# Two query projection tiles held in SBUF, with a gather ring of 13 rows instead of 15

## The chip, the core and the metric

The kernel runs on one core of a Trainium2 chip (trn2). The metric is the device time of one execution in microseconds, lower is better. All arithmetic is in float32. Engines are named as in the profile: PE (matmul) with PEld (its weight loads), DVE (vector), ACT (scalar), POOL (GpSimd) and SP (sync), which only issues transfers here.

## What is computed

One step of a two-layer transformer over one block of 128 prompt tokens (P) and two blocks of 128 sample tokens (S). Each layer normalises and modulates, projects into three groups of attention heads, attends, projects out, normalises again, and then passes each token through a mixer that retrieves single-neuron experts. The part that matters:

```python
def peer_ffn(h, wq, keys, u_tab, v_tab):
    q = (h @ wq).reshape(B, S, PEER_HEADS, 2, half)              # 8 heads, 8 tiles of wq
    s = jnp.einsum('bshcd,hckd->bshck', q, keys)
    s_top, i_top = lax.top_k(s, PEER_TOPK)                       # 16 of 128, twice
    cand = s_top[..., 0, :, None] + s_top[..., 1, None, :]
    best_s, best_i = lax.top_k(cand.reshape(...), PEER_TOPK)     # 16 of 256
    experts = e1 * PEER_N_KEYS + e2                              # 8 x 16 = 128 per token
    gates = jax.nn.softmax(best_s, axis=-1)
    u = jnp.take(u_tab, eb, axis=0)                              # 128 rows of 1024 per token
    act = jax.nn.gelu(jnp.einsum('td,tkd->tk', xb, u))
    return jnp.einsum('tk,tkd->td', gb * act, jnp.take(v_tab, eb, axis=0))
```

With two layers, three blocks and 128 experts for each token, there are 768 gathers of `u` rows and 768 of `v` rows, each of 128 rows of 4 KB.

## The kernel before

**One order for all engines.** `plan` writes out a single list of steps, `STEPS`, and every engine walks it (`walk`), so each engine does its share of the steps in this order. A step is (kind, layer, group, block, number). `weave` mixes the gathers of one block with the side work of the next: while the experts of block b are gathered, the attention and the routing of block b + 1 are done. Gathers are placed by the estimated cost of the side steps passed so far (`COST`, `cost_of`).

**The gather ring.** POOL issues gathers into `expert`, a ring of `RING` = 15 rows of 4 KB in each partition (L660). Gather g waits until the gather g - 15 was used: a `u` row by the dot on DVE (L1529), a `v` row by the accumulation on PE (L968), four rows to a group. The blend has 40 `u` first, then four `v` and four `u` in turn. PE accumulates in the order of the steps, so a `v` group stands behind the side products that come before it in the list.

**The weight tiles.** SP loads 1 MB tiles into `wt`, a ring of `WRING` = 3, by `load_plan`: each tile has the step of its first use and its last, and may be loaded once the last tile in its slot is done (L599 waits on `mm_free`). Five more places lie in buffers that idle in the first stage (`spare_slot`). The query projection of a block has nine steps `route` 0 to 8: step e does the product with tile e (`queries`, L911) and the scores of head e - 1 (L921), so tile e is used in steps e and e + 1. Each tile carries the head's keys too, 1152 KB. The tiles are loaded again for each of the three blocks of a layer.

**The early modulation tiles.** Before the gathers, 40 tiles of `w_mod` stream through the gather ring in pairs of rows (`mod_place`, `mod_slot`, `MOD_RING` = 7 places; the eighth load goes into `wide` once). POOL issues them (L631), each after the tile in its place was used on PE (L718). The gathers begin when all 40 are used.

**Norm rows.** `row` steps spread a gate, gain or bias vector over the partitions (PE L743) and ACT copies it into `rows`, a ring of two. DVE uses one in `ln_x` 0 or `fin` 0 and two in `ln_x` 2 or `fin` 2 (L1232, L1234). `fin` ends a block after its gathers; in two places (S block 2 of each layer) the next block's query step `q_t` follows closely: its transposes are copied by ACT at L1084 to L1087 into `area`, the product's result is rotated by DVE (L1262 to L1267), and that goes back to PE.

`area` holds the keys in its first part and, from column `KV` on, query buffers for attention that the routing step reuses for its searches. `gain` holds the per-head gains of both layers.

Of the kernel before, what the change touches and what calls it, by code (L numbers as in the profile page):

```python
# [22 lines left out]
P = 128  # L23
# [30 lines left out]
RING = 15  # L54
# [6 lines left out]
RROWS = 2  # L61
# [247 lines left out]
MOD_RING = RING // 2  # L309
assert all(early_mod(x) for x in MODS[:EARLY])  # L310
# [42 lines left out]
def spare_slot(what, first):  # L353

    kind, l, i = what
    if l > 0 or first > STEPS.index(("topk", 0, "P", 0, R_HEADS - 1)):
        return None
    if kind == "win" and i in WIN_ORDER[3:5]:
        return WRING + WIN_ORDER.index(i) - 3
    if kind == "wq" and i in (3, 7):  # L360
        return WRING + 2
    return None


def load_plan():
# [4 lines left out]
    for i, (kind, l, s, b, e) in at:  # L370
# [10 lines left out]
        if kind == "route" and e < WQ_T:  # L381
            tiles.append([("wq", l, e), i, i + 1])
# [4 lines left out]
    for n, tile in enumerate(tiles):  # L387
# [6 lines left out]
        if slot in used:  # L394
            issue = used[slot] + 1
        elif slot == WRING + 2:
            issue = STEPS.index(("wout", 0, "P", 0, 0)) + 1
# [10 lines left out]
def trunk_program(nc, t_in, t_out):  # L408
    with ExitStack() as ctx:
# [12 lines left out]
        rows = sb("rows", [P, RROWS, D])  # L422
# [10 lines left out]
        gain = sb("gain", [P, L, G_N])  # L433
# [44 lines left out]
        def views(first, last, *shapes):  # L478
# [13 lines left out]
            (R_HEADS, TOPK), (SLOTS,), (SLOTS,))  # L492
        e1_each = cut(area, KV + 3712, (TOKS * SLOTS,))
# [6 lines left out]
        tile_slots += [area[:, 0:WT]]  # L500
        first_norm = {1: wide[:, WIN:WIN + D], 2: wide[:, WIN + D:WIN + 2 * D]}

        def mod_place(k):

            if k <= MOD_RING:
                return k, 1
            return (k - 1 - MOD_RING) % MOD_RING, (k - 1 - MOD_RING) // MOD_RING + 2

        def mod_slot(k):
            i = mod_place(k)[0]  # L510
            if i == MOD_RING:
                return wide[:, 2048:4096]
            return expert[:, 2 * i:2 * i + 2, :].rearrange("p a d -> p (a d)")


        const_in = sem("const_in")
        cache_in = sem("cache_in")
        w_in_slot = [sem(f"w_in_slot{i}") for i in range(WRING + 3)]
# [6 lines left out]
        mod_landed = [sem(f"mod_landed{i}") for i in range(MOD_RING + 1)]  # L525
# [56 lines left out]
        def _(sp):  # L582
# [10 lines left out]
            for i, (_, _, ring, n, what) in enumerate(loads):  # L593
# [9 lines left out]
                if i == WRING + 1:  # L603
                    for dst, src in ((gain[:], t_in["gain"].partition_broadcast(P)),
# [3 lines left out]
                if ring == "cache":  # L608
                    if n > 0:
                        end = max(i for i, y in enumerate(STEPS) if y[0] == "wout" and y[1] == n - 1 and y[3] == 2 and y[4] == 0)  # L610
                        sp.wait_ge(mm_free, mm_after[end])
                    sp.dma_start(cache[:], t_in["cache"][n]).then_inc(cache_in, 16)
# [9 lines left out]
        def _(pool):  # L622
            table = t_in["experts"].rearrange("e (h d) -> (e h) d", h=2)
            pool.memset(mods[:], 0.0).then_inc(mods_zero, 1)
            for k, (_, l, _, row, c) in enumerate(MODS[:EARLY]):
                if k == MOD_RING + 1:
                    pool.wait_ge(mm_free, mm_after[tile_uses[WRING + 1][2]])
                if k > MOD_RING:
# [5 lines left out]
                if k == MOD_RING:  # L634
# [30 lines left out]
        def _(pe):  # L665
# [15 lines left out]
            def weights():  # L681
                nonlocal tile
                at_slot, turn = tile_uses[tile][3:5]
                pe.wait_ge(w_in_slot[at_slot], 16 * turn)
                tile += 1
                return tile_slots[at_slot]

            for (kind, l, s, b, e), mm, t, slot in walk():
# [211 lines left out]
                if kind == "route":  # L900
# [5 lines left out]
                    def queries():  # L906
                        bank = mm_bank(at_q)
                        w = weights()
# [67 lines left out]
        def _(act):  # L976
# [28 lines left out]
            for (kind, l, s, b, e), mm, t, slot in walk():  # L1005
# [73 lines left out]
                if kind == "q_t":  # L1079
                    routed = n("routed", 2) - 2  # L1080
                    if routed > 0:
                        act.wait_ge(idx_ready, routed)
                    bank = t_wait(t)
# [105 lines left out]
        def _(v):  # L1189
# [51 lines left out]
            def rms(p, c0, c1, g0, l, scale):  # L1241
                link(v.scalar_tensor_tensor(out=p[:, c0:c1], in0=p[:, c0:c1], scalar=scale,
                                            in1=gain[:, l, g0:g0 + c1 - c0], op0=ALU.mult, op1=ALU.mult))
# [51 lines left out]
            def lambdas():  # L1295
                v.wait_ge(const_in, 16 * N_CONST)
                for l in range(L):
                    for i in range(2):
# [4 lines left out]
                    link(v.tensor_scalar(gain[:, l, G_SUB:G_KV], gain[:, l, G_SUB:G_KV], 1.0 - lambda_init(l), None,  # L1303
                                         ALU.mult))
# [8 lines left out]
            for (kind, l, s, b, e), mm, t, slot in walk():  # L1313
# [27 lines left out]
                if (kind, l, b, e) == ("prep", 0, 0, 0):  # L1341
                    lambdas()
                if (kind, l, s, e) == ("heads", 0, "P", 4):
# [17 lines left out]
                if kind == "prep":  # L1361
# [7 lines left out]
                    if e == 1:  # L1369
# [7 lines left out]
                        head_rms(p[:, GQ:GV], 10, ((0, 8, gain[:, l, G_Q:G_K]), (8, 10, gain[:, l, G_K:G_SUB])))  # L1377
# [14 lines left out]
                if kind == "heads":  # L1392
# [30 lines left out]
                    if e == 17:  # L1423
                        head_rms(diff, 4, ((0, 4, gain[:, l, G_SUB:G_KV]),))
# [229 lines left out]
```

## Time and profile before

| | before |
|---|---|
| median of 3 runs | 2481.61 us (2480.0 to 2489.33) |
| span of the profiled execution | 2660.3 us |
| DMA traffic | 980.68 MB, 369 GB/s over the span |
| gathers | 1536, 82.1% of the DMA engines' time |
| PE / DVE / POOL / ACT busy | 65% / 61% / 56% / 13% |

The profiled execution is longer than the timed runs. Rows give times in us from the span's start unless marked ns. In a timeline row the bracket is the idle time of the engine before the instruction and what ended it; "issue" is waiting for nothing that the profile shows, and "remote" or "another core or an unknown queue" is a releaser that it can't name. POOL's `eidx` gathers are `u` rows, `eidx_t` are `v` rows.

### The profile page before, as it was taken

Reading aid. Unit: us, or ns where it says so; the run is one execution under the profiler, and the core shown is the slowest. Engines: PE = TensorE matmul, PEld = TensorE weight load, DVE = VectorE, ACT = ScalarE, POOL = GpSimd, SP = SyncE. Lnnn points to the kernel's source line nnn. Section 1 sums busy time; section 2 is a strip of 40 time slices with the busy share of each in tenths; the row PEclk is TensorE's granted clock in tenths of the full one; section 3 lists DMA queues with packets and bytes.
Section 4 is the critical chain, followed back from the end, with each engine's and each line's share of the span. In section 5 each row is a group of like instructions: output and inputs, shape, how many; then the busy total and the mean of one; then the engine's idle time right before and its main releaser. Section 6 shows DMA issues by size and latency. Waiting matters only on the chain.

```text
span 2660.3 us, 24559 instructions
## 1 busy us (share of the span) xinstructions
PE 1716.3 (65%) x8433; PEld 893.7 (34%) x8433; DVE 1616.4 (61%) x3949; ACT 337.3 (13%) x998; POOL 1491.3 (56%) x1583
## 2 busy tenths in 40 slices
PE   6886759676376666366577585867638667435556
PEld 4564514342143422222344342435214342000101
DVE  3266775676865673954467964547866566854441
ACT  1320013101120100002110101311112010000000
POOL 1105466655656465566455664555665666766664
PEclk8987877888578778687688797788757878777779
DMA  8969899999999999999899999889999999999997
GB/s 315 422 252 364 314 389 367 390 370 394 368 328 401 358 411 413 404 411 410 314 366 387 369 411 355 317 336 354 410 380 328 395 379 411 389 357 377 364 367 296
DMA packets 248333, 980.68 MB, mean 369 GB/s; under 512 B 28001, under 2 KB 29681, under 8 KB 232849
## 3 DMA queue, kind: packets, MB, share of 16 engines
q0 software_dynamic: 226944, 847.35, 82.1%
q1 hardware_dynamic: 19536, 130.80, 12.3%
q8 instruction: 68, 1.11, 0.2%
q10 hardware_dynamic: 1728, 0.95, 0.1%
q14 instruction: 57, 0.46, 0.0%
HBM read 976.47 MB, written 2.52 MB: 368 GB/s over the span
## 4 chain that ended last, share of the span: by engine, by line
PE 17%; issue 12%; POOL 9%; DMA 8%; another core or an unknown queue 8%; DVE 7%; ACT 1%; SPq 0%; DVEq 0%; ACTq 0%; POOLq 0%
POOL expert L660 9%; PE acc L968 6%; DMA expert<-in_experts,eidx_t 4%; DVE expert L1529 3%; PE mmb L911 2%; DMA expert<-in_experts,eidx 2%; PE mmb L779 2%; PE mmb L860 1%; PE ob L887 1%; DMA wt<-in_w_wq 1%; PE trb L867 1%; PE mmb L743 1%; ACT hT L1048 1%; DVE small L1216 0%
## 5 line engine op out<-in xcount | busy, mean ns | idle before, releaser
L660 POOL DMA_INDIRECT expert<-in_experts,eidx x768 | 736.1, 958 | 648.0 <-PE acc L968 261.2
L1529 DVE CUSTOM_DVE_ANT_0 expert<-expert,hb 128x1024 f32<-128x1024 f32 x768 | 904.3, 1218 | 268.1 <-DMA expert<-in_experts,eidx 211.2
L660 POOL DMA_INDIRECT expert<-in_experts,eidx_t x768 | 730.5, 951 | 329.7 <-issue 212.5
L968 PE MATMUL acc<-expert,strip 128*32 128x512 f32 x3072 | 710.8, 725 | 262.2 <-DMA expert<-in_experts,eidx_t 190.5
L968 PEld LDWEIGHTS acc<-expert,strip 128*32 128x32 f32 x3072 | 135.0, 123 | 737.5 <-DMA expert<-in_experts,eidx_t 399.5
L911 PE MATMUL mmb<-hT,wt 128*128 128x128 f32 x1472 | 211.8, 307 | 58.2 <-issue 31.4
L911 PEld LDWEIGHTS mmb<-hT,wt 128*128 128x128 f32 x1472 | 200.3, 220 | 86.7 <-issue 68.9
L769 PE MATMUL mmb<-wt,hT 128*128 128x244 f32 x736 | 178.6, 404 | 33.4 <-issue 12.9
L769 PEld LDWEIGHTS mmb<-wt,hT 128*128 128x128 f32 x736 | 152.8, 211 | 64.6 <-issue 35.3
L1399 DVE TENSOR_REDUCE neg_max<-mmb 128x1 f32<-128x384 f32 (+1 forms) x120 | 55.1, 466 | 165.1 <-PE mmb L860 83.5
L942 PE MATMUL trb<-ident,acts 128*128 128x128 f32 x24 | 9.6, 398 | 171.0 <-DVE acts L1549 100.9
L860 PE MATMUL mmb<-area 32*128 32x384 f32 (+5 forms) x240 | 105.8, 548 | 18.5 <-issue 14.2
L631 POOL DMA_DIRECT2D expert<-in_w_mod x39 | 20.8, 540 | 171.1 <-PE acc L718 118.1
L867 PE MATMUL trb<-ident,area 128*128 128x128 f32 x280 | 66.8, 340 | 64.6 <-issue 46.7
L743 PE MATMUL mmb<-mods,sel 128*128 128x512 f32 x144 | 83.7, 712 | 36.9 <-ACT rows L985 18.4
L1458 DVE MAX8 area<-area 128x8 f32<-128x128 f32 x96 | 23.3, 285 | 134.4 <-ACT area L985 115.1
L985 ACT ACTIVATE area<-mmb 128x256 f32<-128x256 f32 (+3 forms) x126 | 47.9, 388 | 444.0 <-remote 277.4
L779 PE MATMUL mmb<-wt,hT 128*128 128x256 f32 x384 | 96.9, 413 | 10.6 <-issue 4.8
L757 PE MATMUL trb<-ident,tok 128*128 128x128 f32 x128 | 28.5, 363 | 104.4 <-DVEq L1355 44.0
L779 PEld LDWEIGHTS mmb<-wt,hT 128*128 128x128 f32 x384 | 78.4, 208 | 35.6 <-issue 12.0
L867 PEld LDWEIGHTS trb<-ident,area 128*128 128x128 f32 x280 | 37.3, 163 | 124.1 <-issue 95.4
L1116 ACT ACTIVATE area<-trb 128x384 f32<-128x384 f32 (+1 forms) x120 | 50.2, 419 | 222.7 <-remote 118.5
(192 smaller groups left out, 1629.8 us busy)
## 6 DMA issues: line engine op xcount, KB each, us to landing
wt<-in_w_wq SPq DMA_DIRECT2D x46, 1152.0 KB
expert<-in_w_mod POOLq DMA_DIRECT2D x39, 1024.0 KB, 13.8
wt<-in_w_win SPq DMA_DIRECT2D x30, 976.0 KB
wt<-in_w_wout SPq DMA_DIRECT2D x24, 1024.0 KB
expert<-in_experts,eidx POOLq DMA_INDIRECT x768
expert<-in_experts,eidx_t POOLq DMA_INDIRECT x768
wt<-in_w_mod SPq DMA_DIRECT2D x8, 1024.0 KB
wt<-in_w_uq SPq DMA_DIRECT2D x6, 384.0 KB
```

Of the source, the lines that this page charges most:

```text
L660: pool.indirect_dma_start(expert[:, g % RING, :], None, table, bass.IndirectOffsetOnAxis(at, 0)).then_inc(landed[g % RING], 16)
L743: pe.matmul(mm_bank(mm + half)[:], sel[:, e:e + 1].to_broadcast([P, P]), mods[:, half * 512:half * 512 + 512], start=True, stop=True).then ...
L769: m = pe.matmul(bank[:, jj * 256:jj * 256 + IN_C], hT[:, kt, B[jj] * P:(B[jj] + 1) * P], w[:, kt * IN_C:(kt + 1) * IN_C], start=kt == 0, s ...
L779: m = pe.matmul(bank[:, 0:256], hT[:, kt, b * P:(b + 1) * P], w[:, kt * 256:(kt + 1) * 256], start=kt == 0, stop=kt == KT - 1)
L860: pe.matmul(bank[:, 0:K], q_, k_, start=True, stop=True).then_inc(sc_full, 1)
L867: tr = pe.transpose(bank[:, kb * P:(kb + 1) * P], E[:, m % 2, kb * P:(kb + 1) * P], ident[:])
L911: m = pe.matmul(bank[:, i * P:(i + 1) * P], w[:, kt * 256 + i * P:kt * 256 + (i + 1) * P], hT[:, kt, b * P:(b + 1) * P], start=kt == 0, st ...
L968: m = pe.matmul(acc[32 * i:32 * i + 32, cs], strip[:, q % 2, i, at:at + 32], expert[:, (g + i) % RING, cs], start=k < 4, stop=False, skip_ ...
L985: act.activation(dst, src_of(mmb[u % 2]), ACT.Copy).then_inc(mm_free, 1)
L1116: act.activation(ET[:, m % 2, 0:K], bank[:, 0:K], ACT.Copy).then_inc(t_free, 1)
L1399: v.tensor_reduce(neg_max[:, m:m + 1], mmb[at_mm[m] % 2][:, 0:K], X, ALU.max, negate=True).then_inc(nmax_ready, 1)
L1529: v.tensor_tensor_reduce(expert[:, r, :], expert[:, r, :], hb[:], 1.0, 0.0, ALU.mult, ALU.add, dots[:, k:k + 1]).then_inc(dot_ready, 1)
```

## The change

Query tiles 1 and 5 get places of their own (`held`), are loaded once for each layer, and stay until the layer's last block has used them. The gather ring has 13 rows. The norm rows move from a buffer of their own to the query part of `area`, and there are three of them; ACT's first query copy then waits until the rows are used. The gains are kept for one layer at a time; SP loads those of the second layer when the first is done with them. The modulation stream has six places, and its eighth load goes into the held buffer.

```diff
-RING = 15
+RING = 13
-RROWS = 2
+RROWS = 3
+HELD = (1, 5)
+FIRST = 2 * MOD_T
@@ def spare_slot(what, first):
     kind, l, i = what
+    if kind == "wq" and i in HELD:
+        return WRING + 3 + HELD.index(i)
@@ def load_plan():
-        if kind == "route" and e < WQ_T:
+        if kind == "route" and e in HELD and b > 0:
+            next(y for y in tiles if y[0] == ("wq", l, e))[2] = i + 1
+        elif kind == "route" and e < WQ_T:
             tiles.append([("wq", l, e), i, i + 1])
@@
-        elif slot == WRING + 2:
+        elif slot >= WRING + 2:
             issue = STEPS.index(("wout", 0, "P", 0, 0)) + 1
@@ def trunk_program(nc, t_in, t_out):
-        rows = sb("rows", [P, RROWS, D])
+        held = sb("held", [P, len(HELD), WT])
-        gain = sb("gain", [P, L, G_N])
+        gain = sb("gain", [P, G_N])
+        rows = cut(area, KV, (RROWS, D))
-        tile_slots += [area[:, 0:WT]]
+        tile_slots += [area[:, 0:WT]] + [held[:, i, :] for i in range(len(HELD))]
@@
         def mod_place(k):
-            if k <= MOD_RING:
+            if k < FIRST:
                 return k, 1
-            return (k - 1 - MOD_RING) % MOD_RING, (k - 1 - MOD_RING) // MOD_RING + 2
+            return (k - FIRST) % MOD_RING, (k - FIRST) // MOD_RING + 2
         def mod_slot(k):
...
+            if i > MOD_RING:
+                return held[:, i - MOD_RING - 1, 0:2048]
@@ def _(sp):
-                    for dst, src in ((gain[:], t_in["gain"].partition_broadcast(P)),
+                    for dst, src in ((gain[:], t_in["gain"][0].partition_broadcast(P)),
...
                         sp.wait_ge(mm_free, mm_after[end])
+                        sp.dma_start(gain[:], t_in["gain"][n].partition_broadcast(P)).then_inc(gain_in, 16)
                     sp.dma_start(cache[:], t_in["cache"][n]).then_inc(cache_in, 16)
@@ def _(pool):
-                if k == MOD_RING + 1:
+                if k == FIRST:
                     pool.wait_ge(mm_free, mm_after[tile_uses[WRING + 1][2]])
-                if k > MOD_RING:
+                if k >= FIRST:
                     was = next(i for i in range(k - 1, -1, -1) if mod_place(i)[0] == mod_place(k)[0])
                     pool.wait_ge(mod_full, was + 1)
@@ def _(pe):
-            def weights():
+            def weights(at_held=None):
                 nonlocal tile
+                if at_held in held_in:
+                    return held_in[at_held]
                 at_slot, turn = tile_uses[tile][3:5]
                 pe.wait_ge(w_in_slot[at_slot], 16 * turn)
                 tile += 1
+                if at_held is not None:
+                    held_in[at_held] = tile_slots[at_slot]
                 return tile_slots[at_slot]
...
-                        w = weights()
+                        w = weights((l, e) if e in HELD else None)
@@ def _(act):
                 if kind == "q_t":
...
+                    act.wait_ge(rows_used, n("rows", 0))
                     bank = t_wait(t)
@@ def _(v):
+                if (kind, l, s, b, e) == ("prep", 1, "P", 0, 0):
+                    v.wait_ge(gain_in, 16)
+                    sub_gain(1)
```

The other edits read `gain` without a layer index, and split the multiply on it by layer.

## Rows read from the trace of the kernel before

**Rows 1.** The page: span, busy engines, DMA traffic in 40 slices and in sum.
```profile
span 2660.3 us, 24559 instructions
PE 1716.3 (65%) x8433; PEld 893.7 (34%) x8433; DVE 1616.4 (61%) x3949; ACT 337.3 (13%) x998; POOL 1491.3 (56%) x1583
...
DMA packets 248333, 980.68 MB, mean 369 GB/s; under 512 B 28001, under 2 KB 29681, under 8 KB 232849
```

**Rows 2.** The DMA table: queues (packets, MB, share), then issues by tile.
```profile
q0 software_dynamic: 226944, 847.35, 82.1%
q1 hardware_dynamic: 19536, 130.80, 12.3%
...
wt<-in_w_wq SPq DMA_DIRECT2D x46, 1152.0 KB
```

**Rows 3.** Windows: stretch, length, busy time by engine, clock, DMA share, GB/s.
```profile
900.00:1000.00 100.00, 68.14 (x309) 27.18 (x307) 81.93 (x248) 7.20 (x25) 64.21 (x69) 0.80 1.02 411
1000.00:1100.00 100.00, 48.28 (x301) 20.29 (x301) 53.85 (x105) 7.81 (x20) 56.91 (x60) 0.75 1.02 411
1600.00:1700.00 100.00, 60.55 (x269) 28.92 (x268) 45.52 (x88) 20.71 (x66) 51.01 (x54) 0.74 0.88 336
1700.00:1800.00 100.00, 73.56 (x337) 41.82 (x337) 56.70 (x122) 22.01 (x56) 52.95 (x55) 0.80 0.90 337
```

**Rows 4.** Waits of POOL from 200 to 2276 us: us, times, longest.
```profile
POOL expert L660 <- PE acc L968: 291.7, 70, 17.9
POOL expert L660 <- DVE dots L1529: 100.8, 77, 16.7
```

**Rows 5.** Timeline of POOL: start, us, instruction, and the idle time before it.
```profile
241.16 0.94 POOL L660 DMA_INDIRECT expert<-in_experts,eidx  x1 [3.90 <-DVE dots L1529]
...
321.35 0.94 POOL L660 DMA_INDIRECT expert<-in_experts,eidx  x1 [16.73 <-DVE dots L1529]
...
1372.10 0.94 POOL L660 DMA_INDIRECT expert<-in_experts,eidx  x1 [0.31 <-issue]
1388.99 0.94 POOL L660 DMA_INDIRECT expert<-in_experts,eidx  x1 [15.95 <-PE acc L968]
1390.24 0.94 POOL L660 DMA_INDIRECT expert<-in_experts,eidx_t  x1 [0.30 <-issue]
...
1826.58 0.94 POOL L660 DMA_INDIRECT expert<-in_experts,eidx  x1 [14.88 <-PE acc L968]
...
2143.13 0.94 POOL L660 DMA_INDIRECT expert<-in_experts,eidx  x1 [3.65 <-remote]
```

**Rows 6.** Windows: two routing stretches.
```profile
888.00:945.00 57.00, 39.95 (x240) 22.85 (x239) 49.85 (x139) 4.32 (x14) 36.95 (x39) 0.82 1.02 407
2147.00:2215.00 68.00, 48.22 (x299) 33.02 (x299) 47.65 (x144) 5.23 (x17) 42.67 (x45) 0.83 0.99 385
```

**Rows 7.** Line 911's waits; one of them in PE's timeline; two pieces of the chain.
```profile
  DMA wt<-in_w_wq: 12.5, 3
...
2172.85 5.55 PE L911 MATMUL mmb<-hT,wt 128*128 128x128 f32 x32 [6.34 <-DMA wt<-in_w_wq]
...
1398.07 8.60 DMA wt<-in_w_wq
...
2163.57 9.15 DMA wt<-in_w_wq
```

**Rows 8.** The chain that ended last, 1588 to 1769 us: start, us, what.
```profile
1588.35 21.59 another core or an unknown queue
...
1686.40 2.85 PE acc L968 x16
...
1752.93 15.95 another core or an unknown queue
```

**Rows 9.** The window of the last stretch, and DVE's timeline in it.
```profile
2280.00:2650.00 370.00, 188.99 (x552) 35.91 (x551) 168.00 (x294) 10.41 (x33) 239.04 (x254) 0.76 0.96 365
...
2423.06 1.22 DVE L1529 CUSTOM_DVE_ANT_0 expert<-expert,hb 128x1024 f32<-128x1024 f32 x1 [4.74 <-DMA expert<-in_experts,eidx]
```

**Rows 10.** Timelines of POOL, PE and DVE at the first gather.
```profile
195.83 0.53 POOL L631 DMA_DIRECT2D expert<-in_w_mod  x1 [0.33 <-PE acc L718]
211.32 1.00 POOL L660 DMA_INDIRECT expert<-in_experts,eidx  x1 [14.96 <-PE acc L718]
...
207.09 1.93 PE L718 MATMUL acc<-expert,csp 128*32 128x256 f32 x16 [0.55 <-DMA expert<-in_w_mod]
209.54 1.48 PE L718 MATMUL acc<-expert,csp 128*32 128x256 f32 x16 [0.51 <-DMA expert<-in_w_mod]
...
215.69 1.22 DVE L1529 CUSTOM_DVE_ANT_0 expert<-expert,hb 128x1024 f32<-128x1024 f32 x1 [3.38 <-DMA expert<-in_experts,eidx]
```

**Rows 11.** Timelines of PE, ACT and DVE at the query step of layer 0, block 2.
```profile
661.34 0.60 PE L798 MATMUL trb<-ident,wide 128*128 128x128 f32 x4
...
662.71 0.38 ACT L1084 ACTIVATE area<-trb 128x256 f32<-128x256 f32 x1 [0.58 <-PE trb L798]
665.41 0.49 ACT L985 ACTIVATE area<-mmb 128x384 f32<-128x384 f32 x1 [0.70 <-PE mmb L808]
...
680.83 1.28 DVE L1234 SCALAR_TENSOR_TENSOR x<-tmp,small,rows 128x1024 f32<-128x1024 f32 x1
...
696.00 0.29 DVE L1262 TENSOR_TENSOR tmp<-area,rope 128x128 f32<-128x128 f32 x1
```

More of the change, by code:

```diff
@@ L512, in mod_slot @@
                 return wide[:, 2048:4096]
+            if i > MOD_RING:
+                return held[:, i - MOD_RING - 1, 0:2048]
             return expert[:, 2 * i:2 * i + 2, :].rearrange("p a d -> p (a d)")
         const_in = sem("const_in")
+        gain_in = sem("gain_in")
         cache_in = sem("cache_in")
-        w_in_slot = [sem(f"w_in_slot{i}") for i in range(WRING + 3)]
+        w_in_slot = [sem(f"w_in_slot{i}") for i in range(len(tile_slots))]
         cond_in = sem("cond_in")
@@ L524, in trunk_program @@
         mod_added = sem("mod_added")
-        mod_landed = [sem(f"mod_landed{i}") for i in range(MOD_RING + 1)]
+        mod_landed = [sem(f"mod_landed{i}") for i in range(FIRST)]
         first_ready = sem("first_ready")
@@ L633, in _ @@
                     pool.memset(csp[:], 0.0).then_inc(mods_zero, 1)
-                if k == MOD_RING:
+                if k == FIRST - 1:
                     pool.memset(strip[:], 0.0).then_inc(strip_zero, 1)
@@ L679, in t_bank @@
                 return trb
-            def weights():
+            held_in = {}
+            def weights(at_held=None):
                 nonlocal tile
+                if at_held in held_in:
+                    return held_in[at_held]
                 at_slot, turn = tile_uses[tile][3:5]
@@ L1242, in rms @@
                 link(v.scalar_tensor_tensor(out=p[:, c0:c1], in0=p[:, c0:c1], scalar=scale,
-                                            in1=gain[:, l, g0:g0 + c1 - c0], op0=ALU.mult, op1=ALU.mult))
+                                            in1=gain[:, g0:g0 + c1 - c0], op0=ALU.mult, op1=ALU.mult))
             def head_squares(p, heads):
@@ L1302, in lambdas, with sub_gain @@
                                                ).then_inc(lam_dots, 1)
-                    link(v.tensor_scalar(gain[:, l, G_SUB:G_KV], gain[:, l, G_SUB:G_KV], 1.0 - lambda_init(l), None,
-                                         ALU.mult))
+                sub_gain(0)
+            def sub_gain(l):
+                link(v.tensor_scalar(gain[:, G_SUB:G_KV], gain[:, G_SUB:G_KV], 1.0 - lambda_init(l), None, ALU.mult))
             def lambda_ends():
@@ L1376, in _ @@
                         rms(p, CKV, KR, G_KV, l, small[:, 33:34])
-                        head_rms(p[:, GQ:GV], 10, ((0, 8, gain[:, l, G_Q:G_K]), (8, 10, gain[:, l, G_K:G_SUB])))
+                        head_rms(p[:, GQ:GV], 10, ((0, 8, gain[:, G_Q:G_K]), (8, 10, gain[:, G_K:G_SUB])))
                     tb = rope[:, max(b - 1, 0), :]
@@ L1423, in _ @@
                     if e == 17:
-                        head_rms(diff, 4, ((0, 4, gain[:, l, G_SUB:G_KV]),))
+                        head_rms(diff, 4, ((0, 4, gain[:, G_SUB:G_KV]),))
                 if kind == "mix":
```

## The prediction

> **What bounds the kernel now.** I read first the page's busy line and its slices of DMA traffic, then the DMA table, then the windows, then the waits of POOL and the chain of work that ended last. No engine is busy for more than 65% of the span, and the 16 DMA engines are busy nearly all of it; the traffic is 980.68 MB, a mean of 369 GB/s over 2660.3 us [rows 1]. Of that, 82.1% of the DMA time belongs to POOL's queue with the 1536 gathers of 512 KB, and 12.3% to SP's queue with the weight tiles, of which the query tiles (1152 KB each, 46 of them in the weight ring) are the largest group [rows 2]. In the windows the reader should see two rates: 411 GB/s where gathers and weights are both queued, and 336 to 337 GB/s between 1600 and 1800 us, where the DMA share falls to 0.88 and 0.90 [rows 3]. So the DMA engines are the limit for much of the time, and something holds the gathers back for the rest.
>
> What holds them back is the ring. POOL issues a gather every 1.24 to 1.25 us when it is free to, and one gather at 411 GB/s takes 524288 / 411000 = 1.28 us, so POOL just keeps up. It waits 291.7 us in 70 waits for PE's accumulation to release a slot and 100.8 us in 77 waits for a dot of DVE [rows 4]. The long ones are side work on PE: at 1372.10 POOL issues its last gather, and the next one follows at 1388.99, because PE is busy with transposes and projections that stand ahead of the accumulation in its order. Eleven waits of over 8 us lie between 321 and 1827 us; the first and the last are shown beside this one [rows 5].
>
> The timed runs are nearer to the DMA limit than the profile: 980.68 MB in the median of 2481.61 us is 395 GB/s against 369. The profiled execution is 7% longer, so its waits are probably longer than those of a timed run. I form the sum against 2660.3 us, and put the same microseconds on the median; a DMA saving does not shrink with the profile's overhead, a cost that comes from stalls may.
>
> **Bytes removed.** Tiles 1 and 5 of the query projection are loaded once in each of two layers, not three times: 2 x 2 x 2 = 8 loads fewer, 8 x 1.18 MB = 9.44 MB, 0.96% of the traffic. At the 411 GB/s of the saturated windows [rows 3] that is 23.0 us, 2.87 us for each load. All eight leave routing stretches of the sample blocks. Two of these, at 888 to 945 and 2147 to 2215 us, run at a DMA share of 1.02 and 0.99, so the bytes are on the path there; but DVE is busy for 49.85 of 57 us in the first, so part could be hidden behind the searches [rows 6]. Bounds: -23.0 us if the DMA engines limit wherever a load leaves, 0 if DVE does. I take the whole -23.0, since the timed runs are the nearer to saturation.
>
> **Waits for weights removed.** With three weight slots, tile 3 can only be fetched once tile 0 is used, and tile 5 once tile 2 is. PE waits for a query tile three times, 12.5 us in all, the longest 6.34 us at 2172.85, and the chain runs over two such transfers, 8.60 us at 1398.07 and 9.15 us at 2163.57 [rows 7]. With 1 and 5 held, tiles 0, 2 and 3 fill the three slots ahead of the stage, and each later tile is fetched three steps ahead instead of two. Bounds -12.5 and 0; as DVE takes over as soon as PE is early, I take half: -6.
>
> **Two ring slots fewer.** While PE or DVE is late, the ring is the store of landed rows. Each time POOL stops for long enough that all its transfers land, it now stops two gathers sooner, and the DMA engines idle 2 x 1.28 = 2.56 us more. That counts only where the chain returns to gathers before the next stop. Between 1588 and 1769 us the longest pieces of the chain are PE's, ACT's and unknown waits, with no gather and no transfer of one [rows 8]; four of the eleven long waits are in that stretch (1617, 1661, 1689 and 1746 us). I count the other seven: 7 x 2.56 = +18. Bounds: 0, if all are covered; above, if short waits count as well. Between 241 and 2144 us POOL is idle for 3.5 us or more 43 times, the first time for 3.90 us and the last for 3.65 us [rows 5]; if half of them cost the full price, 22 x 2.56 = +56. In the last 370 us there is no side work. POOL is busy there for 239.04 us with 254 gathers at a DMA share of 0.96 [rows 9]; one gather takes 370 / 254 = 1.46 us, so 13 slots hold 19 us, and DVE waits for rows here rather than they for it (4.74 us at 2423.06): 0.
>
> **The start.** The early modulation tiles stream through the same ring, seven places before and six after, with the eighth first load put into the held buffer. POOL issues the last tile at 195.83, PE begins the last product at 209.54, and the first gather goes out at 211.32 [rows 10]. The last loads were issued on releases in quick succession, so one more of them is pushed behind the burst: one load, about 2.5 us as the spacing of PE's last products (207.09 and 209.54) shows. Bounds 0 and +5; I take +2.5.
>
> **New waits, all at 0.** ACT must wait with its first query copy until the norm rows are used, because they share a buffer. Queued behind it on ACT are the other query copies; PE waits for those with the second group of transposes. At 662.71 ACT makes this copy, the rows are last read by DVE at 680.83 to 682.11, and the rotation that needs the result starts at 696.00, after a run of dots [rows 11]. From 682.11 on the query chain needs about 6 us (the copies, transposes, product and last copy run from 661.34 to 665.90 now), so 8 us of cover are left; without the dots it would cost these 6 us in each of two blocks, +12. A third row buffer lets ACT copy a row earlier: 0 to -2. The gain vector is loaded by layer, half at a time, with the same bytes in sum, on SP just ahead of the cache load, behind a wait that is there already; the one DVE multiply on it is moved: 0.
>
> **Sum.** -23.0 - 6 + 18 + 2.5 = -8.5 us: 2651.8 us profiled, and on the median 2473 us.
>
> **Rivals.** (A) The forecast, 2460 to 2487 us, chance 0.45.
> (B) Ring depth decides, and the change is slower. PE stays away from accumulation, POOL stops two gathers earlier, and DVE and PE then wait for rows that would have been there. Above 23 + 6 - 2.5 = 26.5 us, which is ten to eleven full prices of 2.56 us, it turns the sign; with half of the 43 gaps it gives 56 + 2.5 - 23 - 6 = +29.5, so 2511 us. For it: 147 waits on a slot in [rows 4], and the windows in [rows 3] with a DMA share of 0.88 and 0.90. Against it: a wait that ends on a slot costs nothing while a transfer queue is still behind it, and the timed runs have less room for idle DMA engines than the profile. Chance 0.27.
> (C) Depth is free. The first gather is issued at 211.32 and its dot starts at 215.69 [rows 10], 4.4 us later; at 1.28 us each, four gathers in flight cover this, and 13 slots leave nine for rows that wait. If the long side stretches end on compute in any case, the two slots cost 0 and the weight waits go whole: -23.0 - 12.5 + 2.5 = -33, so 2449 us. Chance 0.20. The Trainium skill (DMA: Bandwidth & Descriptors, section on latency and other measured facts) puts the fixed cost of a transfer at about 2 us and higher under load; by that, even fewer in flight would do, and the rule sides with this rival.
> (D) Nothing moves: the bytes leave stretches that DVE sets and the ring's loss is absorbed likewise, 2482 us, chance 0.08.
>
> The same page of the Trainium skill (section on bandwidth) says that for traffic from HBM about 358 GB/s a core binds. The 411 GB/s in [rows 3] is above it, so the measurement decides; by the page's rate the eight loads would be an estimated 26.4 us instead of 23.0.
>
> **Numbers.** The prediction is 2473 us. The range is 2445 to 2513 us: it reaches from just short of the full gain of (C) to (B). This kernel's runs can tell about 0.5% from no change, 12.4 us or 2469.2 to 2494.0 us. Of (A), 0.16 falls below; with (C), and a little of the rest, faster gets 0.38. Same gets 0.36 from (A) and (D), and a little of (B); slower gets 0.26, nearly all (B).
>
> **What would show each step.** The table of issues must have 8 query tiles fewer, and the traffic 971.2 MB. The waits of PE for query tiles should fall below 5 us. POOL's waits on PE and DVE should rise by about 15 to 30 us, and each long one should begin about 2.5 us earlier; the mean rate should be about the same in spite of fewer bytes. The first gather should go out at 212 to 216 us. ACT's first query copy in blocks of this kind should come just behind the second norm row, with the rotation unmoved behind it. The prediction is wrong if the DMA share falls in the stretches where it was 1.0 (then the ring is short there too), if PE's waits for gathered rows grow by more than 25 us, or if the rotation comes later than the dots before it.

## The result, and the profile after

The changed kernel takes 2472.05 us (median of 20 runs, 2465.23 to 2483.89), the kernel before, timed beside it, 2483.61 us (20 runs). The ratio is 0.9957, with a 95% interval from 0.9945 to 0.997: faster by 0.4%, 10.7 us, or 11.6 us by the medians. That is inside the band that the prediction called no change, at its fast end.

The page of the changed kernel, the lines that answer to [rows 1] and [rows 2]: span, busy engines, GB/s in 40 slices, traffic, two queues, the chain of work that ended last by engine, and the issues of the tiles that matter, with the median time to landing.

```profile
span 2462.5 us, 24545 instructions
...
PE 1724.6 (70%) x8433; PEld 830.4 (34%) x8433; DVE 1622.0 (66%) x3949; ACT 336.7 (14%) x998; POOL 1487.1 (60%) x1583
...
GB/s 314 395 270 364 380 355 406 411 384 410 410 409 412 407 411 412 392 413 410 409 410 385 410 393 409 410 411 388 410 410 409 411 411 409 409 409 409 408 402 293
DMA packets 247323, 971.22 MB, mean 394 GB/s; under 512 B 27888, under 2 KB 29568, under 8 KB 232864
...
q0 software_dynamic: 226944, 847.35, 86.7%
q1 hardware_dynamic: 18528, 121.36, 12.1%
...
DMA 37%; PE 23%; DVE 19%; POOL 12%; issue 6%; ACT 2%; POOLq 0%; DVEq 0%; ACTq 0%
...
wt<-in_w_wq SPq DMA_DIRECT2D x34, 1152.0 KB, 8.9
...
expert<-in_experts,eidx POOLq DMA_INDIRECT x768, 11.2
expert<-in_experts,eidx_t POOLq DMA_INDIRECT x768, 11.5
...
held<-in_w_wq SPq DMA_DIRECT2D x4, 1152.0 KB, 9.3
```

The bytes are as forecast: 34 query tiles in the weight ring and 4 in the held buffers where there were 46, and 9.46 MB less. But this page can't be set beside that of the kernel before as it stands: the spans differ by 198 us (2660.3 to 2462.5), the timed runs by 11.6. The traffic line shows where the difference lies. Here every slice after the sixth but the last is at 384 to 413 GB/s; two of the windows of [rows 3] are at 336 and 337. So the kernel before was profiled a second time, unchanged; this is the first experiment.

### The profile page after: what moved, and what is told of

It reads as the page before. It is cut to its first block, busy times and chain, and to the rows that moved or that the text cites. A ratio compares the mean times of both kernels' runs of the same rounds, so it can differ in the third digit from the quotient of the medians.

```text
span 2462.5 us, 24545 instructions
## 1 busy us (share of the span) xinstructions
PE 1724.6 (70%) x8433; PEld 830.4 (34%) x8433; DVE 1622.0 (66%) x3949; ACT 336.7 (14%) x998; POOL 1487.1 (60%) x1583
## 3 DMA queue, kind: packets, MB, share of 16 engines
q1 hardware_dynamic: 18528, 121.36, 12.1%
## 4 chain that ended last, share of the span: by engine, by line
DMA 37%; PE 23%; DVE 19%; POOL 12%; issue 6%; ACT 2%; POOLq 0%; DVEq 0%; ACTq 0%
DMA expert<-in_experts,eidx_t 28%; POOL expert L671 12%; DVE expert L1552 12%; PE acc L985 9%; DMA expert<-in_experts,eidx 8%; PE mmb L928 3%; PE mmb L786 2%; PE mmb L877 1%; PE mmb L796 1%; PE acc L735 1%; ACT hT L1065 1%; DMA held<-in_w_mod 1%; PE ob L904 1%; PE trb L774 1%; DMA expert<-in_w_mod 1%
## 5 line engine op out<-in xcount | busy, mean ns | idle before, releaser
L1552 DVE CUSTOM_DVE_ANT_0 expert<-expert,hb 128x1024 f32<-128x1024 f32 x768 | 911.1, 1218 | 369.3 <-DMA expert<-in_experts,eidx 352.0
L985 PE MATMUL acc<-expert,strip 128*32 128x512 f32 x3072 | 840.1, 702 | 337.5 <-DMA expert<-in_experts,eidx_t 334.5
L985 PEld LDWEIGHTS acc<-expert,strip 128*32 128x32 f32 x3072 | 148.7, 119 | 931.3 <-DMA expert<-in_experts,eidx_t 750.6
L786 PEld LDWEIGHTS mmb<-wt,hT 128*128 128x128 f32 x736 | 148.6, 205 | 34.4 <-issue 13.0
L1002 ACT ACTIVATE area<-mmb 128x256 f32<-128x256 f32 (+4 forms) x198 | 91.3, 463 | 386.7 <-PE mmb L928 255.8
L928 PE MATMUL mmb<-hT,wt 128*128 128x128 f32 x1088 | 134.4, 284 | 8.0 <-ACT hT L1065 8.0
L928 PEld LDWEIGHTS mmb<-hT,wt 128*128 128x128 f32 x1088 | 128.7, 198 | 26.6 <-issue 17.4
L1422 DVE TENSOR_REDUCE neg_max<-mmb 128x1 f32<-128x384 f32 (+1 forms) x120 | 54.8, 466 | 103.0 <-PE mmb L877 102.2
L877 PE MATMUL mmb<-area 32*128 32x384 f32 (+5 forms) x240 | 91.6, 486 | 11.2 <-ACT area L1142 6.9
L796 PEld LDWEIGHTS mmb<-wt,hT 128*128 128x128 f32 x384 | 71.9, 191 | 25.6 <-issue 8.4
L1142 ACT ACTIVATE area<-mmb,neg_max 128x384 f32<-128x384 f32 (+1 forms) x120 | 60.8, 507 | 106.7 <-DVE neg_max L1422 106.5
L760 PE MATMUL mmb<-mods,sel 128*128 128x512 f32 x144 | 70.8, 619 | 0.3 <-ACT area L1002 0.3
L1552 DVE DVE_READ_ACCUMULATOR2_ANT dots<- 128x1 f32 x768 | 63.3, 82 | 0.0
## 6 DMA issues: line engine op xcount, KB each, us to landing
expert<-in_experts,eidx POOLq DMA_INDIRECT x768, 11.2
expert<-in_experts,eidx_t POOLq DMA_INDIRECT x768, 11.5
```

The costliest lines, as they stand in the source:

```text
L760: pe.matmul(mm_bank(mm + half)[:], sel[:, e:e + 1].to_broadcast([P, P]), mods[:, half * 512:half * 512 + 512], start=True, stop=True).then ...
L786: m = pe.matmul(bank[:, jj * 256:jj * 256 + IN_C], hT[:, kt, B[jj] * P:(B[jj] + 1) * P], w[:, kt * IN_C:(kt + 1) * IN_C], start=kt == 0, s ...
L796: m = pe.matmul(bank[:, 0:256], hT[:, kt, b * P:(b + 1) * P], w[:, kt * 256:(kt + 1) * 256], start=kt == 0, stop=kt == KT - 1)
L877: pe.matmul(bank[:, 0:K], q_, k_, start=True, stop=True).then_inc(sc_full, 1)
L928: m = pe.matmul(bank[:, i * P:(i + 1) * P], w[:, kt * 256 + i * P:kt * 256 + (i + 1) * P], hT[:, kt, b * P:(b + 1) * P], start=kt == 0, st ...
L985: m = pe.matmul(acc[32 * i:32 * i + 32, cs], strip[:, q % 2, i, at:at + 32], expert[:, (g + i) % RING, cs], start=k < 4, stop=False, skip_ ...
```

## The experiments

Times are medians; a saving or a loss in us is (ratio - 1) x 2484 us, 2484 being the time of the kernel before in every comparison (2483.71, 2484.38 and 2483.79 us). The interval of a ratio is some 0.0013 to 0.0028 to either side, so a difference of two runs is known to some 5 us either way, with ring 11 to 7 and 9.

### The kernel before, profiled again

No edit.

> The kernel before, for a second profile: the first one spans 2660 us against 2484 us timed, with unknown waits of ACT and POOL and DMA slices down to 300 GB/s. If those belong to that one execution, this span is 2480 to 2490 us, the slices stand at about 410 GB/s, and the long waits of POOL are shorter; if they are the kernel's own, it is 2660 us again.

The page of this second execution of the kernel before.

```profile
span 2481.1 us, 24559 instructions
...
PE 1722.9 (69%) x8433; PEld 839.3 (34%) x8433; DVE 1623.6 (65%) x3949; ACT 336.2 (14%) x998; POOL 1487.6 (60%) x1583
...
GB/s 316 412 236 369 386 348 405 411 411 410 410 409 412 405 411 413 395 414 410 409 412 396 411 384 409 410 411 412 410 409 400 412 411 411 409 409 409 410 409 273
DMA packets 248331, 980.66 MB, mean 395 GB/s; under 512 B 28000, under 2 KB 29680, under 8 KB 232848
...
DMA 43%; PE 21%; DVE 19%; POOL 10%; issue 5%; ACT 2%; DVEq 0%; ACTq 0%; POOLq 0%
...
expert<-in_experts,eidx POOLq DMA_INDIRECT x768, 14.1
expert<-in_experts,eidx_t POOLq DMA_INDIRECT x768, 14.1
```

The span is 2481.1 us, as the timed runs are. The same two windows that stood at 336 and 337 GB/s in [rows 3]:

```profile
1600.00:1700.00 100.00, 81.45 (x436) 47.10 (x435) 69.42 (x166) 22.50 (x58) 58.84 (x62) 0.90 1.03 411
1700.00:1800.00 100.00, 72.02 (x397) 35.12 (x397) 84.23 (x264) 12.67 (x36) 65.37 (x68) 0.90 1.02 411
```

What the kernel before looks like in a timed run is this: from about 370 us to the last slice its DMA engines move 384 to 414 GB/s, with ring 15, and transfers are the largest part of the chain that ended last. The extra 180 us of the first profile, the pieces of unknown wait in [rows 8] and the dips in [rows 3] belonged to that one execution. The windows don't cover the same work in the two profiles, but no slice of the second one from the seventh to the last but one falls under 384 GB/s. In the rest of this text the clean profiles are this one and that of the changed kernel. Their POOL waits over the whole run are, first before and then after:

```profile
POOL expert L660 <- PE acc L968: 263.8, 142, 13.1
POOL expert L660 <- DVE dots L1529: 140.6, 168, 16.6
```

```profile
POOL expert L671 <- PE acc L985: 254.6, 135, 10.4
POOL expert L671 <- DVE dots L1552: 129.4, 158, 16.3
```

Together they fall from 404.4 to 384.0 us. POOL waits less, with two slots fewer. Where the transfers set the pace, its waits are only the slack of an engine that is faster than the DMA engines; they are no measure of what a ring slot is worth.

### The changed kernel again

No edit.

> The changed kernel itself, unaltered, as the reference for the kernels beside it. Both theories: 2472 us, 0.995 to 0.997 of the kernel before. Theory one (traffic): the DMA engines move about 411 GB/s in nearly every stretch of the run, so the eight loads that left are worth 2.87 us each, 23 us, and about 12 us of that is lost elsewhere. Theory two (little of it on the path): the loads are worth about 11 us and the smaller ring nothing.

Measured: 2470.23 us, ratio 0.9949 (0.9936 to 0.9961), -12.7 us, span 2466.7 us. The result stands, and the two results of one kernel, -10.7 and -12.7, show that 2 us can't be told apart here.

One table goes through the experiments that follow. It has one profiled execution of each kernel: the first gather, the time from it to the end, and how much of that time the DMA engines lost (the shortfall against 411 GB/s, summed over windows of 8 us; the first 170 and the last 30 us make 35 to 39 us of it in each). Times are in us.

| ring, tiles held | first gather | from it to the end | lost |
|---|---|---|---|
| 15, none (kernel before) | 211.63 | 2269.5 | 56.2 |
| 15, none, with the side changes | 222.86 | 2269.1 | 54.8 |
| 15, one | 212.47 | 2259.5 | 56.8 |
| 14, one | 212.49 | 2267.2 | 64.6 |
| 13, none | 215.23 | 2275.8 | 61.5 |
| 13, two (after, again) | 211.28, 211.95 | 2251.2, 2254.8 | 61.8, 65.6 |
| 13, two, two norm rows | 224.33 | 2256.1 | 67.2 |
| 13, tiles 0 and 7 | 210.72 | 2264.3 | 72.9 |
| 12, two | 224.54 | 2264.1 | 74.9 |
| 11, two | 217.46 | 2290.9 | 101.9 |
| 11, two, and extra loads | 214.18 | 2309.8 | 101.0 |

Three of these executions have their first gather at 222.86 to 224.54 us, where the others have it at 210.72 to 217.46. They are the three in which TensorE's granted clock from 100 to 125 us was 0.50 or 0.51, the level of 1.2 GHz; in the others it was 0.98 to 1.00, that of 2.4 GHz. Here is that window of ring 15 and of ring 13 with nothing held (the last three columns are the clock, the DMA share and GB/s):

```profile
100.00:125.00 25.00, 24.73 (x137) 14.96 (x135) 8.87 (x32) 7.38 (x34) 2.26 (x5) 0.50 0.79 303
```

```profile
100.00:125.00 25.00, 22.24 (x191) 15.35 (x188) 9.38 (x34) 9.28 (x38) 3.70 (x7) 1.00 0.97 372
```

The three took 5.3 to 10.5 us more than the medians of their kernels (2494.11, 2490.38 and 2482.23 us). So some 10 us of spread arise before the gathers begin, whatever the ring, and the third column leaves them out.

### Ring 13 and nothing held

```diff
+HOLD = False
-    if kind == "wq" and i in HELD:
+    if HOLD and kind == "wq" and i in HELD:
...
-        if kind == "route" and e in HELD and b > 0:
+        if HOLD and kind == "route" and e in HELD and b > 0:
...
-                        w = weights((l, e) if e in HELD else None)
+                        w = weights((l, e) if HOLD and e in HELD else None)
```

> Ring of 13, norm rows and gains as in the changed kernel, but nothing held: tiles 1 and 5 are loaded for every block again (the held buffer stays, and takes only its one modulation tile). This is the price of the small ring alone. Theory one: the ring and the start cost what is missing from 23 us, so about 12 us slower than before, 2495 us. Theory two: no loss, 2483 to 2486 us.

Measured: 2491.46 us, ratio 1.0039 (1.0025 to 1.0053). Without the held tiles the change is slower than the kernel before. Holding them is worth 1.0039 - 0.9949 = 0.009, 22.4 us for eight loads, with the two intervals 18 to 27 (21.2 by the medians). In the table it is 2275.8 against 2251.2 to 2256.1, 20 to 25 us.

### Ring 15 and nothing held

The same edit, and

```diff
-RING = 13
+RING = 15
-HELD = (1, 5)
+HELD = ()
...
-        held = sb("held", [P, len(HELD), WT])
...
-        tile_slots += [area[:, 0:WT]] + [held[:, i, :] for i in range(len(HELD))]
+        tile_slots += [area[:, 0:WT]]
```

> Ring of 15, no held buffer and nothing held; only the norm rows (three, in the query part of the area), their new wait, and the gains by layer are changed. Both theories: the time of the kernel before within 0.1%, since I put the new wait at 0 and the third row at 0 to -2 us. A rival, that the third row or the gains made the gain: 2472 to 2478 us. If the new wait costs its full 6 us in two blocks: 2495 us.

Measured: 2485.94 us, ratio 1.0005 (0.9991 to 1.002). The third norm row, the wait of the query copy, the split gain vector: all three together cost 1.2 us, which is nothing within the interval. Against the run above, the ring from 15 to 13 costs 1.0039 - 1.0005 = 0.0034, 8.4 us (5.5 by the medians; with two intervals of 0.0015, anything from 3 to 14). The table has 2275.8 against 2269.1, 6.7 us, and the loss is 6.7 us larger too.

### One tile held, with ring 15 and with ring 14

```diff
-RING = 13
+RING = 15
-HELD = (1, 5)
+HELD = (1,)
```

> Ring of 15 and only tile 1 held, which just fits: four loads of 2.87 us fewer, 11.5 us, and no loss of depth. Theory one: 2472 us, like the changed kernel, as it gives up half the bytes and gets the ring back. Theory two: half of 11 us, 2478 us.

Measured: 2477.85 us, ratio 0.9973 (0.9956 to 0.9989), 7.9 us below ring 15 with nothing held, for four loads: 2.0 us each, where the run at ring 13 gave 2.8. That median says little: six of the twelve executions took 2471.72 to 2474.29 us and six 2481.4 to 2483.64, and it lies between. In the table four loads are worth 9.6 us, 2.4 each. With ring 14 in its place:

> Ring of 14 and only tile 1 held. With half the saving of the two tiles (10.6 us) and one slot of price (0 to 3 us): 2476 us, like 15 slots with one tile (2477.9). It would be the better version only if the slot from 13 to 14 carries all of the 5.5 us and the tile its full 11.5: 2472 us.

Measured: 2478.0 us, ratio 0.9976 (0.9953 to 0.9999). By the ratios the fifteenth slot is worth 0.7 us, give or take 7; in the table it is 7.7 us, and the loss grows by 7.8. So what it is worth stays open, between nothing and 8 us. Neither kernel is shown to be better than the changed one. What might be, ring 15 with both tiles, can't be built: the changed kernel leaves 512 bytes a partition free and two slots take 8192.

### Ring 12 and ring 11, with both tiles held

```diff
-RING = 13
+RING = 12
```

> The changed kernel with a ring of 12. A ring of 11 cost 34 us against 13, where 15 to 13 cost 5.5. If the price grows steadily (the ring covers fewer of the late stretches with each slot): about 10 to 14 us for this slot, 2480 to 2484 us, and 20 to 24 for the next. If there is a cliff below 12: 2473 us. If the pairs of the modulation stream set it (ring of 13 and 12 have six places there, 11 has five), 12 costs nothing and 11 everything: 2471 us with a first gather as early as before.

Measured: 2485.12 us, ratio 0.9997 (0.9981 to 1.0013), 12 us above ring 13. The gain is gone with one slot fewer. One expectation had been that the places of the modulation stream set the price: rings 13 and 12 have six, ring 11 five. By that ring 12 would have cost nothing; it is out. With ring 11:

> The changed kernel with a ring of 11. From 15 to 13 the price was 5.5 us (2491.5 against 2485.9), start included. If the price per slot is constant: 2470 + 5.5 = 2476 us. If the store in front of late consumers is what counts, the price grows as the ring shrinks: 2485 us or more.

Measured: 2504.63 us, ratio 1.0072 (1.0047 to 1.0096), 18.6 us above ring 12. So the price of depth is no constant: 15 to 13 some 8 us, 13 to 12 12 us, 12 to 11 19 us by the ratios, and 7, 8 to 13 and 27 us in the table, where the time that the DMA engines lost grows by the same amounts. The ratio of ring 11 may hold up to 6 us of the start, as the first gather went out at 217.46 us; the third column does not. Two views say why the price grows. The first is the issue table, here of ring 11:

```profile
expert<-in_experts,eidx POOLq DMA_INDIRECT x768, 8.7
expert<-in_experts,eidx_t POOLq DMA_INDIRECT x768, 8.8
```

A gather takes 14.1 us from issue to landing with ring 15, 11.2 to 11.5 with 13, 8.7 to 8.8 with 11. It is not the transfer that takes so long (at 411 GB/s 512 KB pass in 1.28 us) but the queue ahead of it: 14.1 / 1.28 = 11 gathers of fifteen are under way where gathers alone pass, then 8.9, then 6.8 (an estimate; weight tiles share the engines, and at the mean pace of a gather in 1.48 us it is 9.5, 7.7 and 5.9). Each slot taken away is a gather less in the queue, and the queue is about the time for which POOL may stop before the DMA engines run dry.

The second is one and the same stall of POOL, while PE does a query product, with four rings. POOL's timeline at its end, before, after and with ring 11:

```profile
1698.73 0.94 POOL L660 DMA_INDIRECT expert<-in_experts,eidx  x1 [10.30 <-PE acc L968]
```

```profile
1690.03 0.94 POOL L671 DMA_INDIRECT expert<-in_experts,eidx  x1 [10.34 <-PE acc L985]
```

```profile
1732.86 0.94 POOL L671 DMA_INDIRECT expert<-in_experts,eidx_t  x1 [10.50 <-PE acc L985]
```

And the window of 16 us around it with ring 15 (before), 13 (after), 12 and 11; the last two columns are DMA share and GB/s:

```profile
1686.00:1702.00 16.00, 12.05 (x105) 10.29 (x105) 11.82 (x49) 1.92 (x5) 4.53 (x5) 1.00 1.03 414
```

```profile
1677.50:1693.50 16.00, 15.44 (x137) 13.72 (x136) 12.03 (x49) 1.92 (x5) 4.68 (x5) 1.00 0.94 369
```

```profile
1703.00:1719.00 16.00, 15.44 (x134) 13.72 (x134) 11.86 (x49) 1.92 (x5) 4.56 (x5) 0.99 0.84 323
```

```profile
1720.50:1736.50 16.00, 15.44 (x136) 13.72 (x135) 12.19 (x49) 2.01 (x6) 4.38 (x5) 1.00 0.70 259
```

The stall is as long in all four, 10.3 to 10.5 us. With ring 15 it leaves no mark on the traffic, with 13 the window loses (411 - 369) / 411 x 16 = 1.6 us, with 12 3.4 us and with 11 5.9 us. From 13 to 12 the loss grows by 1.8 us, from 12 to 11 by 2.5: with the same tiles held, a slot costs its 1.28 us or more once the stall outlasts the queue.

From 15 to 13 the window shows more than the ring, since the tiles held differ too. With ring 13 and nothing held it was still full (10.40 us of stall), and with ring 15 and one tile held (10.80 us) it was not quite:

```profile
1698.00:1714.00 16.00, 12.62 (x110) 10.87 (x110) 12.68 (x53) 1.92 (x5) 4.38 (x6) 1.00 1.02 407
```

```profile
1684.00:1700.00 16.00, 15.44 (x133) 13.72 (x133) 11.93 (x49) 1.92 (x5) 4.28 (x5) 0.98 1.01 400
```

SP's timeline during the stall says why, before and after:

```profile
1693.05 4.41 SPq L599 DMA_DIRECT2D wt<-in_w_wq  x2
```

```profile
1684.34 0.33 SPq L609 DMA_DIRECT2D wt<-in_w_wq  x1
```

With nothing held SP loads two query tiles while POOL stands still, 5.7 us of traffic; with tile 1 or both held it loads one. The loads fill the gap that the gathers leave. A load that is taken out of such a stall gives back less than its 2.87 us, and a smaller ring costs more once the loads are gone: the two halves of the change are not independent.

### Bytes added that nobody waits for

On top of ring 11, eight more loads of 1 MB, beside tiles 2 and 6 of the sample blocks, into a buffer that nothing reads.

```diff
-RING = 13
+RING = 11
...
+        spare = sb("spare", [P, 2048])
...
+        spare_in = sem("spare_in")
...
+            spares = 0
...
+                    if what[0] == "wq" and what[2] in (2, 6) and STEPS[tile_uses[n][1]][3] > 0:
+                        if spares:
+                            sp.wait_ge(spare_in, 16 * spares)
+                        sp.dma_start(spare[:], src[:, 0:2048]).then_inc(spare_in, 16)
+                        spares += 1
```

> As the ring of 11, and SP also loads eight more tiles of 1 MB (8.39 MB) in the routing stretches of the sample blocks, into a buffer that nothing reads. Nobody waits for them. If the DMA engines' traffic is what the held tiles save, this is 8.39 MB / 411 GB/s = 20.4 us slower than the ring of 11 without them. If the saving was the wait of PE for its tiles: 0 to 3 us slower.

```profile
span 2524.0 us, 24553 instructions
...
spare<-in_w_wq SPq DMA_DIRECT2D x8, 1024.0 KB, 12.2
```

Measured: 2527.94 us, ratio 1.0172 (1.0145 to 1.02), 24.8 us above ring 11 without them (23.3 by the medians). 8.39 MB at 411 GB/s are 20.4 us. The interval reaches from 16 to 34 us; in the table it is 18.9 us, with the same loss (101.0 and 101.9). PE waits for no query tile in either. So bytes in the routing stretches are on the path nearly whole, although no engine waits for these. This rules out, with ring 11, that DVE's searches hide them, which was the ground for the bound of 0 in the prediction.

### Other tiles held: 0 and 7

```diff
-HELD = (1, 5)
+HELD = (0, 7)
```

> The changed kernel, but tiles 0 and 7 are held instead of 1 and 5: the same bytes leave, but tiles 4, 5 and 6 now are fetched only two steps ahead of their use, as before the change. If only bytes count: 2470 us, like the changed kernel. If a longer lead for the tiles is worth the 6 us that I gave it: 2476 us, with PE waiting for query tiles again.

Measured: 2473.78 us, ratio 0.9959 (0.9942 to 0.9976), 2.5 us above `again`, with intervals that overlap. The bytes are the same. What differs is the lead of the other loads. The waits of the query product, with tiles 0 and 7 held:

```profile
  DMA wt<-in_w_wq: 4.3, 1
```

In the clean profile of the kernel before the same line stood at:

```profile
  DMA wt<-in_w_wq: 18.2, 7
```

In the changed kernel PE has no wait for a query tile at all; with ring 13 and nothing held it has 14.0 us of them in five waits. 14.0 us of PE's waits went, and the saving of 22.4 us is all the same no more than the bytes'. That speaks against a price of their own, but it does not rule out a few us: the difference of 2.5 us between the two choices of tiles is known to 5 us either way, and in the table the kernel with 0 and 7 is 8 to 13 us longer from the first gather on and loses 6 to 11 us more.

### Two norm rows

```diff
-RROWS = 3
+RROWS = 2
```

> The changed kernel with two norm row buffers instead of three; the rows still lie in the query part of the area, with the new wait of ACT. I put the third row at 0 to -2 us. Expected 2470 to 2472 us; if the third row was what made up for the ring: 2476 us.

Measured: 2471.73 us, ratio 0.9944 (0.9923 to 0.9965), beside 0.9949 with three. The third row gives nothing that can be seen.

## Why the prediction was right, and where it was not

The sum was -8.5 us, the measurement -10.7 (-12.7 in the second comparison). The time of 2473 us is 1 us off; the terms are not that good, and that they met there is in part luck.

**Bytes removed, -23.0.** Right within the noise. 22.4 us by the two runs with ring 13 (in which the waits for weights go too), 18.9 to 24.8 us for 8.39 MB put in; the choice of the whole value over 0 was right. With one tile only, four loads gave 7.9 us where the term says 11.5, which its interval allows (9.6 us in the table). The rate of 411 GB/s from [rows 3] is that of all slices at the limit in the clean profiles. It stands above the 358 GB/s that the Trainium skill (DMA: Bandwidth & Descriptors, section on bandwidth) names as what binds for HBM; the same section puts this figure down to two cores of a pair that stream at once, and here the program runs on one core, with which the trace agrees.

**Two ring slots fewer, +18.** This is the term that missed. It measured 8.4 us (5.5 by the medians). What failed is the price of a stall. The prediction charged seven long stalls with 2.56 us each, which holds only where a stall outlasts the queue that is left; with 13 slots a gather still takes 11.2 to 11.5 us to land. From 300 us on, behind the wait ahead of the first gather, the clean profiles have 6 and 7 POOL waits of 8 us or more, and in each only one (16.58 and 16.25 us) is longer than 13.1 us. Over seven stalls 8.4 us are 1.2 us each. The count itself came out near by luck: eleven were read in an execution 180 us longer than a timed run, and four were dropped for pieces of unknown wait that only that execution has. The prediction had seen that the timed runs have less room for idle DMA engines, and then counted from the profile all the same. The term also took the price to be independent of the tiles held, and the loads in the stall above show that it is not.

**Waits for weights, -6.** Missed in size: the waits vanished, as forecast (none against 18.2 us), and the sum has no room for them. With bytes and waits together 29 us were forecast and 22.4 measured (18 to 27), which is already the bytes alone. The version that keeps 4.3 us of wait is 2.5 us slower, within the noise. That the waits were only an effect of saturated DMA engines is argued from this, not shown by itself.

**The start, +2.5.** Missed, 0 in the changed kernel. The first gather goes out at 211.28 us with the change and at 211.63 us in the clean profile before:

```profile
211.28 1.00 POOL L671 DMA_INDIRECT expert<-in_experts,eidx  x1 [15.39 <-PE acc L735]
```

```profile
211.63 1.00 POOL L660 DMA_INDIRECT expert<-in_experts,eidx  x1 [15.09 <-PE acc L718]
```

The second profile of the changed kernel has 211.95 us, just below the 212 to 216 that were forecast. The last product of the modulation begins at 209.91 us with the change and at 209.76 before, and PE waits for its tile in both (0.66 and 0.49 us): one place fewer in the stream did not make it later.

**New waits, 0.** Right, by the mechanism that was named. ACT's and DVE's timelines of the changed kernel at the query step of layer 0, block 2, which answer to [rows 11]:

```profile
645.13 0.38 ACT L1102 ACTIVATE area<-trb 128x256 f32<-128x256 f32 x1 [23.92 <-DVEq L1593]
...
649.51 0.49 ACT L1002 ACTIVATE area<-mmb 128x384 f32<-128x384 f32 x1 [1.92 <-PE mmb L825]
```

```profile
643.71 1.28 DVE L1252 SCALAR_TENSOR_TENSOR x<-tmp,small,area 128x1024 f32<-128x1024 f32 x1
...
659.23 0.28 DVE L1280 TENSOR_TENSOR tmp<-area,rope 128x128 f32<-128x128 f32 x1
```

The copy waits 23.92 us, until 0.14 us after the last read of the norm rows ends at 644.99. The copies that hang on it are done at 650.00, and DVE asks for them at 659.23, after a run of dots: 9.2 us of cover are left (8 forecast). This is one of the two blocks. With ring 15 and nothing held, the wait, the third row and the split gains came to 1.2 us.

**What should have shown.** 8 tiles fewer and 971.2 MB: so. PE's waits for query tiles below 5 us: so. POOL's waits up by 15 to 30 us and each long one 2.5 us earlier: not so, they fell by 20.4 us and the stall above kept its length. The mean rate about the same: 395 and 394 GB/s. Of the three signs that it would be wrong, one showed: the DMA share fell where it had been full, in the stall above from 1.03 to 0.94, and the ninth slice fell from 411 to 384 GB/s, the twenty-eighth from 412 to 388. The ring is a little short there, as that sign said. PE's and DVE's waits for gathered rows grew by 10 us, not by 25 (PE 324.7 to 334.5, DVE 351.8 to 352.0). So the sum came out near because errors cancelled in part. The ring and the start stood 9.6 + 2.5 = 12.1 us too high, the waits for weights 6 us too low, and the terms as measured give -22.4 + 8.4 + 1.2 = -12.8 us where the sum said -8.5. (That this meets the -12.7 proves nothing: the three differences run over the same kernels from one end to the other.)

**The rivals.** (B), that depth decides, falls at 13 slots. With 12 and 11 the same change would have been even or slower by 17.9 us, and there the gathers do stop short, as (B) said; but the four slots from 15 to 11 cost 39 us in all, and (B) charged 56 for two. (C), that depth is free, fails at 13, by 8.4 us, and whether it holds at 14 is open. Its argument was wrong too: it took the number of gathers in flight, four, from the first gather after an idle stretch [rows 10]; under load it is about eleven. The section on latency of the same page of the Trainium skill puts the fixed cost of a transfer at about 2 us and higher under load; the 14.1 us here are for the most part queueing behind other transfers, and the fixed part does not set the ring. (D), that nothing moves, is out by the runs with and without held tiles.

**Open.** What put 180 us into the first profile is not known; PE was busy as long in it as in the second (1716.3 and 1722.9 us), so the extra time is idle time, and TensorE's mean granted clock was 0.790 in the first and 0.845 in the second. Whether one load of 1.18 MB gives its full 2.87 us everywhere (2.8 with ring 13, 2.0 with ring 15 and one tile) lies within the intervals. Each line of the table is one execution, and the three of the changed kernel differ by 5 us in the third column and in the fourth. Why the granted clock fell in three executions is not shown, nor whether the other executions that took some 10 us longer are of this kind, as only one of each kernel was profiled.

## What to carry to other kernels

Compare the span of a profile with the timed median before you count stalls in it; when it is some per cent longer, take another. Where the DMA engines run at one rate in nearly every slice, price an edit by its bytes over that rate, and be slow to add credit for an engine's waits on top. To judge a ring's depth, set the median time from issue to landing beside the issuer's stalls, and look at what other loads fill the queue meanwhile: here a slot cost more each time as the landing time sank to the length of the stalls and below. And before you read a difference of a few us from medians, look whether the executions fall into two groups.

## What the runs showed of the hardware

One core moved 409 to 414 GB/s for slice after slice with gathers of 4 KB a row, and with ring 11, with some 7 gathers under way in place of 11, its full slices were at 406 to 412 too; depth raises no rate, it only bridges stops. Transfers queue for long at this rate: a weight tile of 1152 KB, 2.87 us at 411 GB/s, took 8.4 to 9.3 us in the median, a gather of 1.28 us 14.1 us with 15 slots. POOL is busy for 0.94 us with the issue of a gather of 128 rows and free for the next after 0.30 us more. One execution of a program can be 7% longer than others, with the additional time spread over it as waits that look like the kernel's own. And some executions start 10 us late, after a stretch of 25 us with TensorE's granted clock at 0.50 in place of 1.00.
